# Eight-core decoder-layer kernel: the first stage reordered without its second warm-up, the sample-state sums moved from TensorE to GpSimd, and the last tile's order changed

## The diff under test

Four edits. The list of the first stage: the second filler goes; the last of the four first halves of block 1 moves behind the second pair's transposition; block 1's second halves move ahead of the tiles 12 to 15; block 2's transposition and its copies move ahead of tile 13's squares and of the scaling of tiles 12 and 13. The state sums: the host sends the state feature-major (128 channels by group, row and token), one DMA takes the place of three, and GpSimd folds the rows by halves with 10 instructions, in the stage `tail`; the matmuls, the selection and VectorE's copy go. The last tile: its first half comes before the root and the scaling of the tile before it. The stores' 17 semaphores become one, which counts to 17 x 16.

```diff
-    order += [("warm", 8, 1), ("T", 1, 0), ("E", 1, 0)] + pair(6) + [("W", "shift0"), ("W", "shift1"), ("W", "v")]
-    order += [("a", g, 1, 0) for g in range(4)] + [("T", 1, 1), ("E", 1, 1)]
-    order += [("X", 8), ("X", 9)] + pair(8) + [("X", 10), ("X", 11)] + pair(10)
-    order += [("a", 0, 1, 1), ("X", 12), ("X", 13)] + pair(12) + [("a", 1, 1, 1), ("X", 14), ("X", 15)]
-    order += [("a", 2, 1, 1), ("T", 2), ("E", 2), ("a", 3, 1, 1)]
+    order += [("T", 1, 0), ("E", 1, 0)] + pair(6) + [("W", "shift0"), ("W", "shift1"), ("W", "v")]
+    order += [("a", g, 1, 0) for g in range(3)] + [("T", 1, 1), ("E", 1, 1), ("a", 3, 1, 0)]
+    order += [("X", 8), ("X", 9)] + pair(8) + [("X", 10), ("X", 11)] + pair(10) + [("a", 0, 1, 1), ("a", 1, 1, 1)]
+    order += [("X", 12), ("a", 2, 1, 1), ("T", 2), ("E", 2), ("X", 13)] + pair(12) + [("a", 3, 1, 1), ("X", 14), ("X", 15)]
     order += pair(14) + [("wa", "s"), ("a", 0, 2), ("a", 1, 2), ("T", 3), ("E", 3), ("a", 2, 2), ("a", 3, 2), ("a", 0, 3), ("a", 1, 3)]
...
-        if t == outs[-1]:
-            order += before + [("out", t, 0), ("out", t, 1)]
-        else:
-            order += [("out", t, 0)] + before + [("out", t, 1)]
+        order += [("out", t, 0)] + before + [("out", t, 1)]
...
-                bk = bank("prefix", "psum", 0)
-                pe.wait_ge(s("d_pfx"), 32)
-                pe.wait_ge(s("d_sel"), 16)
-                for g in range(4):
-                    for h in range(2):
-                        ins = e.matmul(bk[:, g * NS:(g + 1) * NS], pfx[:, h, g * 128:(g + 1) * 128],
-                                       sel_sb[:, (h * 4 + g) * NS:(h * 4 + g + 1) * NS], start=h == 0, stop=h == 1)
-                ins.then_inc(s("bank"), up("bank", "prefix"))
...
-                bk = full("prefix")
-                e.tensor_copy(psumT[:, :, :], bk[:, 0:4 * NS].rearrange("p (g c) -> p g c", c=NS)).then_inc(s("psum"), up("psum", 0))
...
+            elif stage == "tail":
+
+                pool.wait_ge(s("d_pfx"), 16)
+                for g, w in enumerate(WINDOWS):
+                    first, n = PBUF + 1 - w, w
+                    while n > 2:
+                        h = n // 2
+                        low = pfx[:, g, first:first + h - (n == w), :]
+                        high = pfx[:, g, first + h:first + 2 * h - (n == w), :]
+                        e.tensor_tensor(low, low, high, ALU.add).then_inc(s("fold"), up("fold", (g, n)))
+                        pool.wait_ge(s("fold"), at("fold", (g, n)))
+                        n = h
+                    if w == 2:
+                        ins = e.tensor_copy(psumT[:, g, :], pfx[:, g, first, :])
+                    else:
+                        ins = e.tensor_tensor(psumT[:, g, :], pfx[:, g, first, :], pfx[:, g, first + 1, :], ALU.add)
+                ins.then_inc(s("psum"), up("psum", 0))
...
-                for h in range(2):
-                    e.dma_start(out=pfx[:, h, :], in_=spd2[h * 120:(h + 1) * 120, :]).then_inc(s("d_pfx"), up("d_pfx", h, 16))
-                e.dma_start(out=sel_sb[:, :], in_=k_sel).then_inc(s("d_sel"), up("d_sel", 0, 16))
+                e.dma_start(out=pfx[:, :, :, :], in_=spT_l.rearrange("p (g j c) -> p g j c", j=PBUF, c=NS)).then_inc(s("d_pfx"), up("d_pfx", 0, 16))
...
-        for t in [SAMPLE] + outs:
-            sp.wait_ge(s(f"d_y{t}"), 16)
+        sp.wait_ge(s("d_y"), 16 * 17)
```

More of the change, by code:

```diff
@@ L82, in _consts @@
         invcw[g] = w / np.minimum(np.arange(16) + 1, w).astype(np.float32)
[L83 to L90, removed]
+    return ident, tril_t, invcw.reshape(1, 64)
 def emit(count):
@@ L104, in emit @@
     spd = din("sp", [NS, PBUF, DA])
+    spT_l = din("spT_l", [128, 4 * PBUF * NS])
     cT_l = din("cT_l", [128, 8 * NC_GATE])
@@ L122, in emit @@
     k_tril = din("k_tril", [128, 128])
-    k_sel = din("k_sel", [120, 128])
     yp = dout("yp", [T, D])
@@ L210, in emit @@
     ones_f = sb("ones_f", [128, 128], F32, O_UG + 14848)
-    pfx = sb("pfx", [120, 2, 512], F32, O_SGA + 8704)
-    sel_sb = sb("sel_sb", [120, 128], F32, O_SGA + 12800)
+    pfx = sb("pfx", [128, 4, PBUF, NS], F32, O_SGA + 8704)
     lng_bc = sb("lng_bc", [128, 512], F32, O_SGA)
@@ L1059, in sp_program @@
                 sp.wait_ge(s("xn"), at("xn", 7))
-                spd2 = spd.rearrange("t j c -> (t j) c")
-                for h in range(2):
-                    e.dma_start(out=pfx[:, h, :], in_=spd2[h * 120:(h + 1) * 120, :]).then_inc(s("d_pfx"), up("d_pfx", h, 16))
-                e.dma_start(out=sel_sb[:, :], in_=k_sel).then_inc(s("d_sel"), up("d_sel", 0, 16))
+                e.dma_start(out=pfx[:, :, :, :], in_=spT_l.rearrange("p (g j c) -> p g j c", j=PBUF, c=NS)).then_inc(s("d_pfx"), up("d_pfx", 0, 16))
                 e.dma_start(out=lng_bc[:, :], in_=lng_row.partition_broadcast(128)).then_inc(s("d_ln"), up("d_ln", 0, 16))
@@ L1096, in sp_program @@
                 sp.wait_ge(s("y_s"), at("y_s", 0))
-                e.dma_start(out=ys, in_=x_out[SAMPLE][:, :]).then_inc(s(f"d_y{SAMPLE}"), up(f"d_y{SAMPLE}", 0, 16))
+                e.dma_start(out=ys, in_=x_out[SAMPLE][:, :]).then_inc(s("d_y"), up("d_y", SAMPLE, 16))
             elif stage == "out" and at_ == [8, 0]:
@@ L1106, in sp_program @@
                     sp.wait_ge(s("y_left"), at("y_left", t))
-                    e.dma_start(out=out[:, 0:512], in_=x_out[t][:, 0:512]).then_inc(s(f"d_y{t}"), up(f"d_y{t}", 0, 16))
+                    e.dma_start(out=out[:, 0:512], in_=x_out[t][:, 0:512]).then_inc(s("d_y"), up("d_y", t, 16))
                 else:
                     sp.wait_ge(s("y"), at("y", t))
-                    e.dma_start(out=out, in_=x_out[t][0:rows[t], :]).then_inc(s(f"d_y{t}"), up(f"d_y{t}", 0, 16))
-        for t in [SAMPLE] + outs:
-            sp.wait_ge(s(f"d_y{t}"), 16)
+                    e.dma_start(out=out, in_=x_out[t][0:rows[t], :]).then_inc(s("d_y"), up("d_y", t, 16))
+        sp.wait_ge(s("d_y"), 16 * 17)
         sp.wait_ge(s("d_y_right"), 16)
@@ L1135, in make_in_maps @@
     f = lambda a: np.ascontiguousarray(np.asarray(a, dtype=np.float32))
-    ident, tril_t, invcw, sel = _consts()
+    ident, tril_t, invcw = _consts()
     x_prompt, x_sample = f(inp["x_prompt"]), f(inp["x_sample"])
@@ L1159, in make_in_maps @@
         "fg_row": f(inp["final_gain"]).reshape(1, D),
-        "k_ident": ident, "k_tril": tril_t, "k_sel": sel,
+        "k_ident": ident, "k_tril": tril_t,
     }
@@ L1167, in make_in_maps @@
         m["sp"] = f(state_pool[0, c * NS:(c + 1) * NS])
+        m["spT_l"] = f(m["sp"].transpose(2, 1, 0).reshape(4, 128, PBUF * NS).transpose(1, 0, 2).reshape(128, 4 * PBUF * NS))
         cT = np.zeros((NC_GATE, D), np.float32)
```

## The program it belongs to

```python
h = rmsnorm(x, norm_gain) * (1.0 + scale[:, None]) + shift[:, None]
z = h @ w_in
a, ga, u, v, gb, ma, mb = jnp.split(z, [int(i) for i in cuts], axis=-1)

def pool_mixer(a, prefix, pos0, pool_w, pool_b, pool_scale):
    ext = jnp.concatenate([prefix, a], axis=1)
    ...
    for k, w in enumerate(WINDOWS):          # 2, 4, 8, 16; 128 channels each
        ...
        outs.append(s / cnt[None, :, None])  # mean over the last w positions
    pooled = jnp.concatenate(outs, axis=-1).astype(a.dtype) - a
    y = jnp.einsum('btgc,gcd->btgd', pooled.reshape(B, T, G_A, GC_A), pool_w) + pool_b
    return y.reshape(B, T, D_A) * pool_scale, ext[:, -P:]

yb, new_v = spatial_gate(u, v, ...)          # layernorm of gelu(v), then a 128x128 map over positions
merged = sigmoid(ma) * (ya * silu(ga) @ w_branch_a) + sigmoid(mb) * (yb * silu(gb) @ w_branch_b)
x = x + gate[:, None] * (merged @ w_out)
y = rmsnorm(x, final_gain)
```

## The kernel as it stood

| | |
|---|---|
| median of 3 runs | 440.01 us (439.41 to 440.19) |
| profiled execution: time | 439.93 us |
| profiled execution: span of the slowest core, 4 | 438.4 us |
| spans of the 8 cores | 435.3 to 438.4 us |
| TensorE busy | 404.5 us, 92% |
| VectorE, ScalarE, GpSimd busy | 54%, 42%, 25% |
| chain that ended last | TensorE 89%, DMA 6%, ScalarE 2% |

### One profiled run, no edit

One profiled execution on the slowest core, in us unless ns is written; L12 is line 12 of the kernel. 1 busy time (PEld: TensorE's weight loads), 2 busy tenths in 40 slices (PEclk: granted clock), 3 DMA queues, 4 the chain that ended last, 5 costly groups with the idle time before them and its releaser, 6 DMA issues.

```text
span 438.4 us, 7415 instructions; the slowest of 8 cores (435.3 to 438.4 us)
## 1 busy us (share of the span) xinstructions
PE 404.5 (92%) x2434; PEld 220.1 (50%) x2448; DVE 235.4 (54%) x410; ACT 182.2 (42%) x323; POOL 108.3 (25%) x147
## 2 busy tenths in 40 slices
PE   0269799999999999999999999999999999999993
PEld 0234555445555565555555555554545555444441
DVE  0242664567799576942322323223227567788884
ACT  0617645887634333334222222221212222577765
POOL 1400550067400754020222122151112232300000
PEclk9987999999999999999999999999999999999997
DMA  7999997739995230085060000069910221396343
GB/s 163 213 285 340 239 161 120 187 52 146 159 168 88 40 59 2 0 108 85 2 102 1 1 1 0 1 82 159 213 76 1 84 109 54 86 322 272 161 166 154
DMA packets 28319, 51.15 MB, mean 117 GB/s; under 512 B 1551, under 2 KB 18439, under 8 KB 28265
## 3 DMA queue, kind: packets, MB, share of 16 engines
q0 software_dynamic: 17744, 18.88, 30.5%
q1 hardware_dynamic: 10393, 31.53, 22.0%
q10 hardware_dynamic: 144, 0.26, 0.2%
HBM read 60.71 MB, written 9.28 MB: 160 GB/s over the span
## 4 chain that ended last, share of the span: by engine, by line
PE 89%; DMA 6%; ACT 2%; issue 1%; DVE 1%; POOL 0%; ACTq 0%; DVEq 0%; POOLq 0%
PE pbk L377 45%; PE pbk L564 11%; PE pbk L453 7%; PE pbk L541 6%; PE pbk L536 6%; DMA w_scale<-w_ada 6%; PE pbk L475 6%; PE pbk L411 1%; PE pbk L511 1%; PE pbk L548 1%; PE pbk L556 1%; PE pbk L523 1%; PE pbk L464 1%; PE pbk L431 1%; ACT xlo L706 0%
## 5 line engine op out<-in xcount | busy, mean ns | idle before, releaser
L1026 POOL TENSOR_TENSOR mergedT<-sma,smb 128x412 bf16<-128x412 bf16 (+1 forms) x40 | 41.9, 1047 | 141.9 <-DVE smb L905 141.9
L902 DVE TENSOR_TENSOR sma<-pbk,sma 128x412 bf16<-128x412 f32 (+1 forms) x40 | 23.5, 588 | 98.1 <-PE pbk L536 97.3
L377 PE MATMUL pbk<-hT,w_ma 128*128 128x412 bf16 (+1 forms) x320 | 62.4, 338 | 0.0
L377 PE MATMUL pbk<-hT,w_mb 128*128 128x412 bf16 (+1 forms) x320 | 62.4, 337 | 0.0
L665 ACT ACTIVATE sma<-pbk 128x412 bf16<-128x412 f32 (+1 forms) x40 | 20.6, 514 | 95.7 <-PE pbk L377 95.5
L564 PE MATMUL pbk<-w_out,mergedT 128*128 128x512 bf16 x250 | 54.9, 379 | 0.3
L377 PEld LDWEIGHTS pbk<-hT,w_ma 128*128 128x128 bf16 x320 | 31.0, 97 | 25.2 <-issue 0.9
L377 PEld LDWEIGHTS pbk<-hT,w_mb 128*128 128x128 bf16 x320 | 31.2, 98 | 24.7
L564 PEld LDWEIGHTS pbk<-w_out,mergedT 128*128 128x128 bf16 x256 | 25.0, 98 | 30.1
L453 PE MATMUL pbk<-hT,w_a 128*128 128x512 bf16 (+1 forms) x156 | 31.5, 355 | 3.9 <-DVE hT L800 1.9
L541 PE MATMUL pbk<-ug,w_bab 128*128 128x412 bf16 (+1 forms) x160 | 34.5, 337 | 0.0
(11 more groups left out here) (155 smaller groups left out, 536.7 us busy)
## 6 DMA issues: line engine op xcount, KB each, us to landing
xin<-xp SPq DMA_DIRECT2D x8, 512.0 KB, 16.6
xhi<-xp SPq DMA_DIRECT2D x8, 512.0 KB, 19.3
w_f<-w_out SPq DMA_DIRECT2D x2, 2048.0 KB, 10.3
xlo<-xp SPq DMA_DIRECT2D x8, 512.0 KB, 9.7
yp<-xhi SPq DMA_DIRECT2D x8, 512.0 KB, 5.3
yp<-xlo SPq DMA_DIRECT2D x7, 512.0 KB, 2.6
w_scale<-w_ada POOLq DMA_DIRECT2D x2, 1024.0 KB, 21.9
wa_f<-w_in SPq DMA_DIRECT2D x2, 1024.0 KB, 25.5
```

Of the source, the lines that this page charges most:

```text
L377: ins = e.matmul(bk[:, 0:c1 - c0], w[:, k, j * 128:(j + 1) * 128], hT[:, k, c0:c1], start=k == 0, stop=k == 7)
L902: e.tensor_tensor(sma[n % 3][:, 0:w], bk[:, 0:w], sma[n % 3][:, 0:w], ALU.mult).then_inc(s("t1"), up("t1", (i, p)))
L1026: e.tensor_tensor(mergedT[:, i, c0:c1], sma[n][:, 0:c1 - c0], smb[n][:, 0:c1 - c0], ALU.add).then_inc(s("merged"), up("merged", (i, p)))
```

## Measured

The kernel now needs 1.0% less time.

| | before | changed |
|---|---|---|
| median time | 439.86 us | 435.50 us |
| ratio to before, 95% interval | | 0.9899, 0.9879 to 0.9918 |
| the same two kernels once more, beside the last experiments | 439.88 us | 435.24 us; 0.9884, 0.9868 to 0.9901 |
| profiled execution: time | 439.93 us | 435.56 us |
| its span, slowest core | 438.4 us, core 4 | 434.0 us, core 0 |

The kernel is 4.4 us faster; 433.8 us was forecast, so 1.7 us of the 6.1 did not come.

The account below looks back on a forecast made before the run. TensorE, busy 404.5 of 438.4 us, was taken as the bound. First stage 4.1, state sums 1.7 and last tile 0.3 sum to 6.1; 439.93 - 6.1 = 433.8 us, own range 432.5 to 435.2, with small losses to 436.6.

Parts of the forecast that it names:

- First stage, 4.1 forecast: First stage: dropping the filler and reordering brings block 3's transposition and the shift matmuls 4.1 us earlier; ends 4.4 and 2.9.
- two scalings give 51.9: Block 2's transposition: root of tiles 10 and 11 ends at 50.51, two scalings at 0.68 follow; transposition ends 53.05, nothing lost.
- the walk's quarter of 0.49: Block 3's transposition: after the last scaling at 59.7, only a quarter of a transposition, 0.49 us, remains, giving 60.2.
- don't move: First stage: GpSimd's own load issues, behind which the root for tiles 10 and 11 stands, keep their times.
- The clock rival: First stage: without the filler TensorE's clock falls to 1.2 GHz until block 2 is transposed, 10.5 us more, 444.3; chance 0.03.
- State sums, 1.7 forecast: Tail: TensorE loses 16 instructions, 1.69 us, all kept unless VectorE loses more than 0.64 us; its end is 1.0.
- 6.4 us are there for 3.5: Tail: GpSimd's fold takes about 3.5 us, and 6.4 lie between GpSimd being free and VectorE reading `psumT`.
- the rival of 0.08: Tail: GpSimd and VectorE get in each other's way, the fold ends after VectorE wants it, about 2 us, 435.8; chance 0.08.
- Once VectorE waits, nothing slows the fold: Tail: with a fold of 11.7 us the time would be 438.5, but VectorE's waiting makes 2 us nearer, 435.8.
- The rule on elementwise work: State sums: the skill puts elementwise work on VectorE, two-input operations taking about twice as long on GpSimd; forecast cost nothing.
- Last tile, 0.3 forecast: The end: the last tile's first half fills ScalarE's 0.41 us wait before scaling tile 6; at most 0.4, 0.3 taken.
- The load rival: First stage: `w_shift` or tile 15 lands some 2 us later, about 1.8 us of the gain lost, 435.6; chance 0.10.

Follow-up runs that it names:

- the last experiments: The change with w_v's load issue and the squares of tiles 14 and 15 moved, and the samples' column later: 433.75 us, beside the change's 435.24.
- later samples' column: The changed kernel with the first channel group's samples' column computed together with the second's, two pooling steps later: 434.16 us (0.9866).
- the fold moved early: The changed kernel with GpSimd's fold moved into the v stage, in four pieces behind tiles 5, 7, 9 and 11: 437.68 us (0.9942).

## Afterwards

### Why the prediction was right and wrong

The direction, the range and the order of the terms were right; two terms were too large. That the time came out beside two rivals' 435.6 and 435.8 is chance: no load was late on the slowest core, and the fold cost 0.96 us of the 2 it was priced at. Of its own signs of being right, the shift matmuls without a DMA as releaser and the last tile first came; of those of being wrong, two did, a fold of over 7 us and a wait of TensorE on `s_mid`.

- **First stage, 4.1 forecast, 3.3 measured.** The step that failed is "two scalings give 51.9". The root of tiles 8 and 9 ended only at 49.98, so VectorE had four scalings to make in a row, 2.98 us, and the transposition ended at 53.82 (53.58 on the forecast's clock, for 53.05); the root of 10 and 11, at 1.14 for 0.69 us, was slow beside them but ended with the second of them (51.55) and so held nothing up by itself. In the kernel before, the root of 8 and 9 ended at 49.40 (below), from where four scalings end at about 52.1, not 51.9. Of the 0.5, 0.3 is this; the rest came ahead of it (the second pair's transposition 0.1, the half-block matmuls behind it 0.2). Block 3 lost 0.3 more, most of it in its last two steps: the two scalings ended 1.53 us behind the root, for 1.4, and the transposition 0.75 behind the last scaling, for the walk's quarter of 0.49. That GpSimd's load issues "don't move" held for their start, 3.15 us behind block 0's end in both kernels, but they ended 7.01 us behind it (48.85) for 6.69 (48.28), and the root of 8 and 9 with them 0.3 later: they had become the bound. With `w_v`'s issues and the squares moved, 25.28 us were reached. The forecast's walk gives 25.5 (67.1 - 41.59), but with the squares where they were, so that the two agree is partly chance. The range took 2.9 for this term at its upper end, which held, and 1.5 for the sums, though their own stated end was 1.0. The last load issue and the root of 8 and 9 in the kernel before (core 4):

```profile
47.53 0.75 POOL L989 DMA_DIRECT2D w_v<-w_in  x1
...
48.69 0.71 POOL L964 TENSOR_TENSOR rr<-rr,negh 128x2 f32<-128x2 f32 x1
```

- **The filler** was worth 1.57 us in the old order, near its own 1.73, since ScalarE, on whom TensorE waited next, was itself waiting for TensorE. The clock rival, whose 64 half-block matmuls should be 56 (9.5 us, not 10.5), did not come: in the new gap the granted clock stays at 1.00 with TensorE busy 1.06 of 2 us (start:end, us, busy of PE, PEld, DVE, ACT, POOL, clock, DMA share, GB/s; core 0):

```profile
42.00:44.00 2.00, 1.06 (x18) 0.87 (x14) 1.17 (x2) 2.00 (x5) 0.00 (x0) 1.00 1.02 317
```

- **State sums, 1.7 forecast, 0.74 measured.** "6.4 us are there for 3.5" failed on the 3.5: the ten instructions do take 3.0 where nothing holds them, as priced, but 7.68 at that place. This is the rival of 0.08, for which the text had the right witness, the root of 1.43 us, and drew the wrong price from it: it spread the 0.82 over all instructions as an unlikely end, where the row shows one GpSimd instruction waiting out VectorE's. The same timeline of the kernel before has two of these beside the root, which ended at 104.96, 0.04 behind the second:

```profile
103.33 0.69 DVE L826 TENSOR_TENSOR stg_sw<-stg_sw,stg_tril 128x512 f32<-128x512 f32 x1
104.51 0.41 DVE L832 CAST WtT<-stg_sw 128x512 bf16<-128x512 f32 x1
```

"Once VectorE waits, nothing slows the fold" was right, and is why the loss stopped at 1.12 us of VectorE's time. The sentences on who waits for whom held; of the 0.64 us of TensorE's slack, 0.41 were there (later samples' column, core 4, where nothing waits for the fold: `s_mid` ends at 132.89, and L483 starts at 133.30).
- **The rule on elementwise work** was weighed by its speed on GpSimd and found to cost nothing. Speed was indeed not the matter; what the move shared with VectorE was.
- **Last tile, 0.3 forecast, 0.48 measured; semaphores 0 and 0.** From the end of tile 6's root on ScalarE (430.35) to the last half's squares (433.06) it took 2.71 us, now 2.26 (426.63 to 428.89): more than the one wait of 0.41 that the term counted, of which 0.20 are even left. Where the rest came from was not taken apart.
- **The load rival** did not set the change's time: `w_shift` landed at 64.99 on core 0, 3.0 us ahead of its matmuls. But tile 15 did come late on cores whose block 0 ended early: in the change on core 4 (38.88 us), where it landed at 55.45, ScalarE stood 0.84 for it and TensorE 1.19, and the stretch took 28.43 us for 26.18. That core's span, 433.6, is 0.4 under the slowest. With the last tile's old order such a core was the slowest.

### What to carry to other kernels

Work that moves to GpSimd is priced by what VectorE runs beside it: a 0.2 us add cost 2.9, and the cure was not a faster fold but asking for its result two steps later in VectorE's queue. When a wait is taken out of a chain, ask who comes next and whether he is himself waiting for you; if so, the gain runs through, and the next bound is whatever depends on neither, here another engine's load issues. And keep TensorE's remaining waits short: with the fold moved early, the same wait, twice as long, was followed by a lower clock on three of eight cores.

### What the runs showed of the hardware

**VectorE holds GpSimd out, for as long as its instructions follow each other.** An add that takes 0.22 us where VectorE stands ends 0.01 to 0.18 us behind VectorE's instructions: behind those with two tensor inputs (2.94 beside L699), behind a scan, which has two as well (2.15), and behind a multiplication of one bf16 tensor into float32 (1.87); beside the batch statistics they are not touched. The Trainium skill (SBUF — State Buffer, Who interferes with whom) states it: the two engines share a pair of ports, locked for a whole instruction, by VectorE's instructions with two SBUF inputs or in a mode that uses both ports, into which a multiplication by a scalar can fall; one-input instructions outside it don't contend. The runs agree in each case; the prediction had gone by another page. That one, the Trainium skill (GPSIMD Engine Reference, 8 Key points), speaks of contention and not of a loser that stands still.

**Behind a wait of 1.7 us TensorE's clock fell on some cores.** In the kernel with the early fold, stretch by stretch on core 1, behind the wait of 1.77 (columns as above):

```profile
134.00:136.00 2.00, 0.87 (x7) 0.49 (x8) 1.83 (x4) 0.00 (x0) 0.00 (x0) 0.94 1.05 162
136.00:138.00 2.00, 2.00 (x7) 0.91 (x6) 1.76 (x3) 0.00 (x0) 0.00 (x0) 0.50 0.24 43
138.00:140.00 2.00, 2.00 (x9) 0.97 (x8) 1.72 (x3) 1.80 (x2) 0.00 (x0) 0.71 0.00 0
140.00:142.00 2.00, 2.00 (x14) 1.14 (x12) 1.12 (x6) 1.02 (x2) 0.55 (x1) 1.00 0.00 0
```

Cores 2 and 3 show the same, and these three take 180.94 us from the samples' gating to the output matmuls for 179.26 on the other five: 1.7 us, as much as the wait. All eight cores had this wait, of 1.71 to 1.77 us, and the other five kept 1.00. With the last tile's old order, core 1 fell to 0.50 behind its wait of 1.80 at block 3's transposition. But the kernel before, with 1.76 in its first stage, kept 1.00, and without its filler so did seven cores after 1.9 and one after 2.10. So the length of the wait alone does not decide; what does stays open.

**The last store took longer in most pairs of neighbours that ended together.** Taking the cores as pairs (0 and 1, 2 and 3, and so on) over all fourteen profiles: in 14 pairs the last stores are issued within 0.35 us of each other, counted from each core's own start, and in 11 of these both take 3.1 to 3.6 us to the end of the span; of the 7 pairs 0.39 to 0.58 us apart, two do so and five take 2.8 to 2.9; where they lie over 0.6 us apart, the later one takes 2.8 to 3.0. That the cores of a pair start at the same moment is not shown. The Trainium skill (Trainium Architecture — The Big Picture, The hierarchy (trn2)) has each such pair share one HBM stack; no run here separates that from other causes.
